# A streaming encoder layer on eight cores: order around x, stream keys, conv norm and sigmoid, and the softmax's inverse sums moved behind the weighting

**Profiler page.** One profiled execution on the slowest core, in us unless ns is written; L12 is line 12 of the kernel. 1 busy time (PEld: TensorE's weight loads), 2 busy tenths in 40 slices (PEclk: granted clock), 3 DMA queues, 4 the chain that ended last, 5 costly groups with the idle time before them and its releaser, 6 DMA issues.

```text
span 424.0 us, 7453 instructions; the slowest of 8 cores (418.8 to 424.0 us)
## 1 busy us (share of the span) xinstructions
PE 413.0 (97%) x2927; PEld 381.0 (90%) x2927; DVE 231.4 (55%) x510; ACT 181.0 (43%) x356; POOL 96.9 (23%) x164
## 2 busy tenths in 40 slices
PE   7999899999999999999999999999999999999997
PEld 7999889988889888878886779999999999999997
DVE  0576766895799799998789761434222222220000
ACT  2645654574269699799942357313000000000000
POOL 1010002132379888877214000000000000000000
PEclk9999988999999999999999999999999999999999
DMA  7999934410301200109998923788887878876882
GB/s 178 318 312 327 318 128 148 150 49 2 99 3 49 101 0 0 51 0 276 325 366 249 230 81 99 231 261 279 267 257 271 279 261 270 268 241 200 264 272 66
DMA packets 28489, 79.98 MB, mean 189 GB/s; under 512 B 4400, under 2 KB 10648, under 8 KB 28200
## 3 DMA queue, kind: packets, MB, share of 16 engines
q1 hardware_dynamic: 28456, 79.52, 59.0%
HBM read 76.59 MB, written 2.91 MB: 188 GB/s over the span
## 4 chain that ended last, share of the span: by engine, by line
PE 83%; DMA 8%; DVE 5%; ACT 2%; issue 1%; SPq 0%; DVEq 0%
PE ps L857 20%; PE ps L603 16%; PE ps L870 10%; DMA buf<-in_x 5%; PE ps L686 4%; PE ps L687 4%; PE ps L688 4%; PE ps L752 4%; PE ps L751 3%; PE ps L753 3%; PE ps L778 3%; DMA buf<-in_w_main 3%; PE ps L703 2%; PE ps L722 2%; PE ps L798 1%
## 5 line engine op out<-in xcount | busy, mean ns | idle before, releaser
L603 PEld LDWEIGHTS ps<-buf,buf 128*128 128x128 f32 x768 | 99.1, 189 | 6.3 <-issue 5.5
L603 PE MATMUL ps<-buf,buf 128*128 128x144 f32 (+1 forms) x768 | 101.0, 290 | 1.1 <-DVE buf L1482 0.6
L857 PE MATMUL ps<-buf,buf 128*128 128x144 f32 x704 | 86.6, 286 | 0.0
L857 PEld LDWEIGHTS ps<-buf,buf 128*128 128x128 f32 x704 | 86.4, 190 | 0.0
L1298 DVE TENSOR_SCALAR_CACHE_REDUCE buf<-buf,buf 128x1024 uint8<-128x1024 f32 (+1 forms) x34 | 43.4, 1277 | 0.9
L870 PE MATMUL ps<-buf,buf 128*128 128x144 f32 x352 | 43.3, 286 | 0.0
L870 PEld LDWEIGHTS ps<-buf,buf 128*128 128x128 f32 x352 | 43.2, 190 | 0.0
L686 PE MATMUL ps<-buf,buf 128*128 128x346 f32 (+1 forms) x120 | 42.4, 354 | 0.6 <-DVE buf L1257 0.6
L1046 ACT ACTIVATE buf<-buf,buf 128x1040 uint8<-128x1040 f32 x32 | 37.0, 1156 | 6.5 <-DVE buf L1320 3.4
L687 PE MATMUL ps<-buf,buf 128*128 128x346 f32 (+1 forms) x120 | 39.7, 331 | 0.0
L688 PE MATMUL ps<-buf,buf 128*128 128x346 f32 (+1 forms) x120 | 39.5, 329 | 0.0
(11 more groups left out here) (172 smaller groups left out, 560.6 us busy)
## 6 DMA issues: line engine op xcount, KB each, us to landing
buf<-in_w_main SPq DMA_DIRECT2D x92, 512.0 KB, 5.3
buf<-in_w_down SPq DMA_DIRECT2D x16, 512.0 KB, 6.0
buf<-in_w_kv SPq DMA_DIRECT2D x9, 512.0 KB, 11.4
buf<-in_x SPq DMA_DIRECT2D x8, 433.0 KB, 11.2
buf<-in_w_down SPq DMA_DIRECT2D x8, 384.0 KB, 4.4
buf<-in_cache_k SPq DMA_DIRECT2D x1, 2048.0 KB, 16.2
buf<-in_cache_v SPq DMA_DIRECT2D x1, 2048.0 KB, 20.1
bias_scr<-buf SPq DMA_DIRECT2D x1, 1536.0 KB, 6.4
```

The costliest lines, as they stand in the source:

```text
L603: l = mm(dst, w[:, k0 + k], v, start=k == 0, stop=k == len(src) - 1)
L857: l = mm(dst, tile(step)[:, k], h2[:, k], start=k == 0, stop=k == KD - 1)
```

**Starting point.**

- time, median of 3 runs: 425.19 us (425.16 to 425.73)
- the profiled execution: 425.79 us
- its span on the slowest core (core 2): 424.0 us
- spans of the 8 cores: 418.8 to 424.0 us
- busy on core 2: TensorE, VectorE, ScalarE, GpSimd: 413.0, 231.4, 181.0, 96.9 us

**Computes.**

```python
h = _rmsnorm(x, norm_mix_g)
proj = h @ w_in           # q, k, v, iq, ik, iw, glu, ga, gc
# indexer: score = sum over heads of relu(iq . ik) * iw; keep the 256 best admissible keys of each query
logits = q . k_sel * HEAD_DIM ** -0.5 + bias
p = softmax(logits)
attn = p @ v_sel
u = ga_in * sigmoid(gb_in)
c = silu(_layernorm(causal_conv31(u) + conv_dw_b))
merged = sigmoid(ga) * (attn @ w_attn_out) + sigmoid(gc) * (c @ w_conv_out)
x = x + merged @ w_out
x = x + (silu(h2 @ w_ffn_gate) * (h2 @ w_ffn_up)) @ w_ffn_down      # h2 = rmsnorm(x)
```

**Change tried.**

- Order around x: ScalarE runs `x_tile(7)` after `squares(2)` and `unit_root(1)`, with `unit_root(2)` and `squares(3)` directly behind it and the split of the index queries last. VectorE runs `unit_done(1)` before `near_table` and `x_low(7)`.
- Stream keys: `high_keys()` is parted. `signs()` (the copy out of the bank and the sign mask) stays; the other three passes follow the next `unit_done`.
- Softmax: `normalize` becomes `inverse_sum`, which makes the reciprocal alone. `turn` waits for the exponentials instead of the scaled table. Each `pv` has two more matmuls that lay the inverse sums of the two heads out over the columns beside the product; ScalarE copies those to `attn`, and VectorE multiplies the product into them. For the stream, ScalarE's copy takes the inverse sums as a scale.
- Conv norm: VectorE adds the four channel tiles up (`add_channels`, once for `acc` and once for the squares) and TensorE's sums are one matmul each. Gate 15 goes ahead of `conv_var`.
- Sigmoid: its table is loaded right behind the conv norm's root, and it runs in two halves, attention gates first.

```diff
-            s += [("conv_var", 0), next(gates)]
+            s += [next(gates), ("conv_var", 0)]
...
-                pe.wait_ge(S("p_made"), p + 1)
+                pe.wait_ge(S("exp_done"), p + 1)
...
-                        l = mm(dst[half(e), 0:P], vn[:, k, h * HD:h * HD + HD], pt[POS[h] % 4][:, k],
-                               start=k == 0, stop=k == KD - 1)
+                        mm(dst[half(e), 0:P], vn[:, k, h * HD:h * HD + HD], pt[POS[h] % 4][:, k],
+                           start=k == 0, stop=k == KD - 1)
+                pe.wait_ge(S("rc_made"), POS[2 * c + 1] + 1)
+                for e in range(2):
+                    p = POS[2 * c + e]
+                    l = mm(dst[half(e), P:2 * P], rc[:, p:p + 1].to_broadcast([P, HD]), ident)
                 l.then_inc(S("job_done"), 1)
...
-                for j in range(CT):
-                    l = mm(dst, ones_c, src[:, j], start=j == 0, stop=j == CT - 1)
-                l.then_inc(S("job_done"), 1)
+                mm(dst, ones_c, src).then_inc(S("job_done"), 1)
...
-                    conv_norm("conv_sum", acc, ("conv_made", CT - CONV_DVE), ("conv_made_dve", CONV_DVE))
+                    conv_norm("conv_sum", tap, ("conv_added", 1))
                 elif kind == "conv_var":
-                    conv_norm("conv_var", sqc, ("sqc_made", 1))
+                    conv_norm("conv_var", tap, ("conv_added", 2))
...
             unit_root(0)
-            x_tile(7)
             squares(2)
             unit_root(1)
+            x_tile(7)
+            unit_root(2)
+            squares(3)
...
-            squares(3)
-            unit_root(2)
...
-                    ac(attn[:, i, 0:P], done(step)[:, 0:P], ACT.Copy).then_inc(S("attn_made"), 1)
+                    ac(attn[:, i, 0:P], done(step)[:, P:2 * P], ACT.Copy).then_inc(S("attn_scale"), 1)
                 elif kind == "pv_s":
-                    ac(o_s, done(step)[:, 0:P], ACT.Copy).then_inc(S("o_s_made"), 1)
+                    act.wait_ge(S("rc_made"), POS[H] + 1)
+                    ac(o_s, done(step)[:, 0:P], ACT.Identity, scale=rc[:, POS[H]:POS[H] + 1]).then_inc(S("o_s_made"), 1)
...
                     inverse_root(rsc, done(step)[:, 0:EXT]).then_inc(S("conv_rs"), 1)
+                    act.preload_act_table_set("sigmoid_and_others")
...
-                    ac(gates, gates, ACT.Sigmoid).then_inc(S("gates_on"), 1)
+                    for e in range(2):
+                        g = slice(KD * e, KD * e + KD)
+                        ac(gates[:, g], gates[:, g], ACT.Sigmoid).then_inc(S("gates_on"), 1)
...
                 if k == KD - 1:
-                    unit_done(1)
                     add_squares()
                     unit_done(2)
...
             convolve(4)
+            unit_done(1)
             near_table()
             x_low(7)
...
                 elif kind == "heads_s":
-                    high_keys()
+                    signs()
+                    keys_open = True
                 elif kind == "ms" and i >= U_IK - 1:
                     unit_done(i)
+                    if keys_open:
+                        high_keys()
+                        keys_open = False
...
-                ch.link(ve.reciprocal(rc[:, v], sums[:, v]))
-                w = LS if ORDER[p] == H else NP
-                ve.tensor_scalar(lp[p % 3][:, 0:w], lp[p % 3][:, 0:w], rc[:, v], None, ALU.mult).then_inc(S("p_made"), 1)
+                ve.reciprocal(rc[:, v], sums[:, v]).then_inc(S("rc_made"), 1)
...
+            def add_channels(tiles):
+
+                ve.tensor_reduce(tap, tiles.rearrange("p j t -> p t j"), AX.X, ALU.add).then_inc(S("conv_added"), 1)
...
+                    if i == ATT - 3:
+                        dve.wait_ge(S("conv_made"), CT - CONV_DVE)
+                        dve.wait_ge(S("conv_made_dve"), CONV_DVE)
+                        add_channels(acc)
+                    if i == ATT - 1:
+                        dve.wait_ge(S("sqc_made"), 1)
+                        add_channels(sqc)
+                elif kind == "pv":
+                    src = done(step)
+                    dve.wait_ge(S("attn_scale"), i + 1)
+                    ve.tensor_tensor(attn[:, i, 0:P], src[:, 0:P], attn[:, i, 0:P], ALU.mult).then_inc(S("attn_made"), 1)
```

**After the run.** The edit saved 1.0% of the run time.

The changed kernel takes **421.82 us** (median of 4 runs, 420.23 to 422.39) against 425.43 us for the kernel before, run beside it (4 runs, 425.16 to 425.73). The comparison's ratio is 0.9899, with an interval of 0.9873 to 0.9924: faster, by about one per cent. The forecast was 418.8 us, so 3.0 too low; the median lies 0.1 above the range's upper end (421.7), and by the ratio (0.9899 x 425.19 = 420.9) the change is inside it.

A forecast was written before the change was run, and what follows sets the result against it. TensorE, busy 97% of the span, was taken to bound the kernel. Core 7's 420.0 - 0.25 - 0.05 - 2.4 gave a span of 417.3 us; with time outside the span, 418.8 was predicted, range 416.9 to 421.7.

The forecast's parts named there:

- Part 1: Order around x: the 2.0 us wait at L703 and its clock fall go; worth 4.0 us on the slowest core.
- rival B: The clock still falls on a late core, at the sparse token norms: 420.5 us, up to 421.5; chance 0.20.
- Part 2: Stream keys: unit_done goes ahead of three key passes, ending a 0.6 us TensorE wait; worth 0.25 us, bounds 0 and 0.6.
- Part 3: Softmax's inverse sums behind the weighting: VectorE scalings go, TensorE gets 0.24 us per head pair; worth 0.05, bounds -0.5 and +0.7.
- Part 4: Conv norm sums, sigmoid halves and the way to the output: a gain of 2.4 us in sum.
- 2 x 1.07: Two conv norm sums of eight instructions become sums of two: 2.1 us off TensorE.
- the 0.9 us wait goes, with 0.5 to spare: Before the conv norm's second sum: 2.6 us of VectorE steps hidden behind 3.1 us of TensorE work.
- The new wait of 1.15: Inside attn_out 0, for VectorE's multiplication behind ScalarE's table load and copy: 1.15 us in place of about 0.2.
- C: The order around x brings nothing, since unit 4 waits for the last tile of x itself: 422.5 us; chance 0.07.
- F: Slower: the strided VectorE reductions are dear, using up the gain from 5.5 us each, 427 at 6.5; chance 0.03.
- D: The added 1.15 us wait before the output isn't there, as load or copy fits in elsewhere: 417.6 us; chance 0.07.
- E: The added sigmoid table load holds ScalarE for twice its row, 1.28 us more: 420.1 us; chance 0.03.

The follow-up runs named there:

- after_again: The changed kernel itself, unaltered, run again for more executions; ratio 0.9897 against the kernel before.
- keys_back: The changed kernel with the stream keys in one piece again, high_keys() whole in front of unit_done; 423.35 us.
- scaling_back: The changed kernel with VectorE scaling the whole softmax tables again and no inverse sums behind the product; 423.28 us.
- x_order_back: The changed kernel with only the order around x put back as before the change; 423.63 us.
- mult_first: The changed kernel with the sigmoid's table loaded behind the last weighting's copy and VectorE multiplying the last weighted values before the conv norm's product; ratio 0.9820, median 418.68 us.
- norms_spread: The changed kernel with the 9 token norms put between the full matmuls of unit 5, two at a time; ratio 0.9909, median 421.92 us.
- spread_and_late: The changed kernel with token norms spread through unit 5, a later sigmoid table load and the last weighted values multiplied before the conv norm's product; ratio 0.9879, 420.4 us.

**Why the prediction was right or wrong.**

**Part 1, the mechanism: right.** L703's wait is gone, unit 4 isn't held by the last tile of x, and no core of the profile falls where that wait stood. **Its size, "worth 4.0 us" for the slowest core: wrong, and this is the larger miss.** The step that failed is "Core 7 has no wait at L703 among its rows and stays at 420.0": I took the next cores' spans of one execution as a floor that nothing else touches, with cores 6 and 7 keeping the clock that they had. But core 7's 420.0 held a fall of its own, at the entrance of x; its windows in the kernel before:

```profile
10.00:12.00 2.00, 2.00 (x8) 2.00 (x8) 0.00 (x0) 0.12 (x1) 0.00 (x0) 0.50 1.02 268
12.00:14.00 2.00, 2.00 (x12) 2.00 (x11) 0.00 (x0) 0.00 (x0) 0.00 (x0) 0.69 1.01 307
```

That is (0.50 + 0.31) x 2 = 1.6 us that come and go from one execution to the next. With eight cores some core falls in nearly every execution: the slowest was a fallen one in all nine executions counted of the changed kernel. Its mean slowest span, 419.6, plus the 2.2 of the other parts gives 421.8 as what part 1 left of 424.0: 2.2, not 4.0. That sets four executions against one; the executions beside after_again say much the same, 423.6 - 419.4 - 2.2 = 2.0, no more than the wait itself. So **rival B** is what happened, to which I gave 0.20: the latest core at full clock (418.0) is 0.7 above the sum's 417.3, 0.5 of it from the other parts, and the fall puts 1.6 on top. Its price of 1.7 a fall was right (1.4 to 1.7 measured); its chance should have been that of any core of eight falling. And the earlier trace rows already showed two cores below 1; a third, core 0 (422.5 us, clock 0.996), stands in the same table; the prediction passes over it.

**Part 2, 0.25:** keys_back says 0.4 at the keys themselves, 0.65 with the unexplained 0.25 at the output. Mechanism right (POOL's added wait is 0.2), size low, inside the bounds of 0 to 0.6 without that. The rows of two cores at full clock, core 1 before and core 0 now, say the same: unit 4 starts at 52.09 and 53.77, a `logits` of the attention at 196.84 and 198.14, so the lag of the second core behind the first shrinks from 1.68 to 1.30.

**Part 3, 0.05: the size was low, inside its bounds.** On the same two cores the first weighting starts at 216.47 and 217.77, the conv norm's first sum at 245.93 and 246.89: the lag shrinks from 1.30 to 0.96, a gain of 0.34 where the sum had 0.05. Two terms were off. The new multiplication stands behind VectorE's copy of a turned half, and that copy seems to be what TensorE waited for at L798 (on core 2 before, it ends at 228.02 and the transposes start at 228.12); so the copy gains the whole scaling of 0.75 and not 0.4, and the wait of 0.7 goes altogether; and the third pair paid nothing where I took 0.12. The pair's price was right, 0.22 where I took 0.24. That scaling_back comes to nothing is no proof of the 0.05: it also takes out what the prediction books under part 4.

**Part 4, 2.4: 0.8 too high.** From that sum to the end of the span the two cores' lag goes from 0.96 to -0.65, 1.6 us. Two terms failed. "2 x 1.07" was 0.89 + 0.82 = 1.7, because the row of eight (1.42) overlaps the next instructions by 0.1 to 0.2 and the pair takes 0.40 to 0.46, not a quarter. And "the 0.9 us wait goes, with 0.5 to spare" kept 0.3. The reduction of 128x696 took 1.35 us where I took 0.9 (the bounds 0.4 and 3.5 hold it), which alone would have left 0.05; the hand-overs between the engines take about 0.25 more (the first sum ends at 247.49 and the second starts at 250.75, with 3.0 us of steps between), and TensorE's other work covers 2.95 of this and not 3.1. The Trainium skill, "VectorE: DVE Perf Modes", section "Rules for kernel authors", calls `tensor_reduce` the slowest operation of that engine; these rows agree as far as products go, 1.35 us against 0.88 for one over the same 696 elements, but a scan in the kernel before (L1338) took 2.33 us for 1040, more for each element. The new wait of 1.15 came out at 1.10, and the 0.6 at `attn_out` 4 went. All three together: 2.2 from unit 4 to the end on the mean of the cores (2.3 on these two), against 0.25 + 0.05 + 2.4 = 2.7. That this sum is only 0.5 off is in part luck, as parts 2 and 3 were too low where part 4 was too high.

**The rest of the 3.0:** the sum's 417.3 became 419.6, 2.3 more, of which 0.5 are parts 2 to 4 and 1.8 part 1. Outside the spans lay 1.9 instead of 1.8, I had taken 0.3 off for the median of the three runs shown, and the median lies 0.3 above the mean of the four runs.

**The other rivals.** C (the order brings nothing) is out by x_order_back, F (a reduction from 5.5 us) by the rows above. D (no added wait) did not happen, but mult_first shows that it can be had. E: the added load takes 1.28 us from 253.41, and the copy starts at 254.70, 0.01 behind it. The Trainium skill's "ScalarE: Activation LUTs", section "What ACT_TABLE_LOAD costs", would have 1.38 us of drain there besides; in these rows there is no room for it, neither in front of the load (the root's Exp starts at 253.04 and takes 0.35) nor behind.

**What to carry to other kernels.**

When the time is that of the slowest of many cores, a stall that each core pays with some chance has to be forecast as the worst of all cores over several executions: look for falls of the clock on every core of the profile, and take their number as a chance, before taking any core's span as a floor. After a change that adds an operation on a second engine, put its table load and its neighbours in the order in which TensorE will ask for their results: one load and one product moved were worth 1.3 us, more than half of what parts 2 to 4 brought. And a trick that takes work off an engine with slack (nine scalings of 0.75 us on VectorE) for a few instructions on the engine that binds may come to nothing.

**What the runs showed of the hardware.**

TensorE's clock can fall to 1.2 GHz (0.50 of 2.4) behind a stretch in which the engine counts as busy throughout. 18 instructions of a single column in 2.0 us, among other short ones, were followed by a fall on one to five of eight cores in eight of the nine profiles that have them in this place; 36 in 4.0 us on all eight. Two at a time between matmuls of 346 columns brought none on the eight cores of norms_spread's profile, nor of spread_and_late's. A fall costs 1.4 to 1.7 us (364.6 to 366.0 from unit 4 to the end); one of double length cost 3.0 (367.55 on core 4 of after_again).

It can fall behind a wait too, but the same wait doesn't always bring it. Behind L703 cores 0 and 2 of the kernel before fell after 2.1 and 2.0 us, its other five cores with that wait (1.3 to 1.8) did not. At the entrance core 7 of the kernel before fell after 1.98 us; core 5 of spread_and_late fell after waiting 2.59 us for x, and its 16 matmuls took 4.09 us; core 1 waited 3.17 in the same execution and took 2.60:

```profile
10.47 4.09 PE L632 MATMUL ps<-buf,buf 128*128 128x174 f32 x16 [2.59 <-ACT buf L1015]
...
10.45 2.60 PE L632 MATMUL ps<-buf,buf 128*128 128x174 f32 x16 [3.17 <-ACT buf L1015]
```

What tells the last two apart no run here shows.
